# Moving the row sums of two pre-norms inside the fifth weight unit in a hybrid decoder trunk

## The edit

In the mixing input, norm_sum moves into the unit `head`, ahead of its fifth step (k = 4), in both layers; before, it stood ahead of that unit in layer 0 and behind it in layer 1. The turning follows unit `head + 1`, where `head` is 3 in layer 0 and 4 in layer 1: one unit later than before in layer 0, behind the same unit in layer 1. In the FFN, norm_sum moves from behind the fifth unit (i = 4) to ahead of that unit's fifth step.

```diff
+SUM_STEP = 4
...
                     pe.wait_ge(consts_loaded, 16)
-                    if layer:
-                        project("in", head, tiles(h_hi), tiles(h_lo))
-                        head += 1
-                    norm_sum("mix_pre")
+                    def sum_inside(k):
+                        if k == SUM_STEP:
+                            norm_sum("mix_pre")
+
                     for m in range(head, IN_FM):
-                        project("in", m, tiles(h_hi), tiles(h_lo))
-                        if m == head:
+                        project("in", m, tiles(h_hi), tiles(h_lo), before=sum_inside if m == head else None)
+                        if m == head + 1:
                             pe.wait_ge(rstd_ready, count(rstd_ready, layer, 1))
...
                     for p in range(2, FT):
                         for i in (2 * p, 2 * p + 1):
-                            if i == 5:
-                                norm_sum("ffn_pre")
...
                             wait_split(pe, layer, U_FF + i)
                             for k in range(KT):
+                                if i == 4 and k == SUM_STEP:
+                                    norm_sum("ffn_pre")
                                 mm = gate_up_step(i, k)
                             mm.then_inc(unit_used, 1)
```

## The program it belongs to

```python
for l in range(DEPTH):
    h = rms_norm(x, norm_mix_pre[l])
    parts = jnp.split(h @ w_in[l], splits, axis=-1)   # MLA, mLSTM, dilated attention inputs
    ...
    x = x + rms_norm(y @ w_out[l], norm_mix_post[l])
    h = rms_norm(x, norm_x_pre[l])
    x = x + rms_norm(memory_cross_attention(h, mem_n, ...), norm_x_post[l])
    h = rms_norm(x, norm_ffn_pre[l])
    y = swiglu(h, w_gate_up[l], w_down[l])            # (silu(g) * u) @ w_down
    x = x + rms_norm(y, norm_ffn_post[l])
```

## The kernel as it stood

| what | value |
|---|---|
| median of 3 runs (lowest to highest) | 1653.46 us (1652.97 to 1655.12) |
| the profiled execution's own time / its span | 1652.96 us / 1651.2 us |
| TensorE busy | 1582.8 us, 96% |
| VectorE / ScalarE busy | 54% / 44% |
| TensorE waiting for a w_lo (L1412), whole span | 10.6 us in 5 waits |
| TensorE waiting for o_gate (L1475) | 3.6 us in 2 waits |
| granted TensorE clock, 861 to 869 us and 888.5 to 896 us | 0.79 and 0.77 |
| granted TensorE clock, 40 to 48 us and 492 to 500 us | 1.00 and 1.00 |

### Profiler output for the unedited kernel

How to read it: one execution, slowest core, us unless ns; L and a number is a source line. 1 busy time by engine, 2 the same in 40 slices (tenths; PEclk the granted TensorE clock), 3 DMA queues, 4 the chain that set the end, 5 groups by cost and what they waited for, 6 DMA issues and landing times.

```text
span 1651.2 us, 18993 instructions
## 1 busy us (share of the span) xinstructions
PE 1582.8 (96%) x7428; PEld 1242.7 (75%) x7428; DVE 896.1 (54%) x1384; ACT 720.6 (44%) x1216; POOL 20.1 (1%) x26
## 2 busy tenths in 40 slices
PE   6999899999999999999999989999999999999996
PEld 5776568976778888888777655788867788888884
DVE  4866645845375555542278666458445555555322
ACT  4634644624444444432255356456244444444320
POOL 0000010000000000000000001000000000000000
PEclk9999999999999999999999999999999999999998
DMA  6221003520322333333322210135202323233221
GB/s 233 90 77 46 20 5 130 185 92 24 95 84 90 94 98 102 90 102 92 100 77 77 64 52 1 65 123 158 90 27 76 102 90 102 96 96 102 90 90 51
DMA packets 38536, 143.45 MB, mean 87 GB/s; under 512 B 4272, under 2 KB 4400, under 8 KB 37936
## 3 DMA queue, kind: packets, MB, share of 16 engines
q1 hardware_dynamic: 38448, 142.25, 26.9%
HBM read 140.13 MB, written 2.10 MB: 86 GB/s over the span
## 4 chain that ended last, share of the span: by engine, by line
PE 87%; DVE 6%; ACT 4%; issue 2%; DMA 1%; SPq 0%; DVEq 0%; ACTq 0%
PE bank L566 24%; PE bank L568 23%; PE bank L567 23%; PE bank L847 2%; PE bank L877 2%; PE bank L955 2%; PE bank L945 2%; PE bank L653 1%; PE bank L864 1%; PE bank L654 1%; PE bank L657 1%; PE bank L787 1%; ACT w_hi L1024 1%; PE bank L776 1%; DVE w_lo L1412 1%
## 5 line engine op out<-in xcount | busy, mean ns | idle before, releaser
L1412 DVE TENSOR_TENSOR w_lo<-raw,w_hi 128x1024 fp32r<-128x1024 f32 x254 | 310.5, 1225 | 389.4 <-ACT w_hi L1024 387.0
L566 PE MATMUL bank<-h_hi,w_hi 128*128 128x512 f32 x1216 | 484.6, 399 | 21.9 <-DVE w_lo L1412 10.6
L567 PE MATMUL bank<-h_lo,w_hi 128*128 128x512 f32 x1216 | 475.6, 391 | 0.0
L568 PE MATMUL bank<-h_hi,w_lo 128*128 128x512 f32 x1216 | 475.4, 391 | 0.0
L1024 ACT ACTIVATE w_hi<-raw 128x1024 fp32r<-128x1024 f32 x254 | 266.0, 1051 | 188.1 <-DMA raw<-w_in 181.1
L566 PEld LDWEIGHTS bank<-h_hi,w_hi 128*128 128x128 f32 x1216 | 229.4, 189 | 80.9 <-issue 23.2
L567 PEld LDWEIGHTS bank<-h_lo,w_hi 128*128 128x128 f32 x1216 | 229.6, 189 | 50.2 <-issue 3.4
L568 PEld LDWEIGHTS bank<-h_hi,w_lo 128*128 128x128 f32 x1216 | 229.5, 189 | 48.3
L566 PE MATMUL bank<-a_hi,w_hi 128*128 128x512 f32 x352 | 137.1, 389 | 0.0
L568 PE MATMUL bank<-a_hi,w_lo 128*128 128x512 f32 x352 | 137.0, 389 | 0.0
L567 PE MATMUL bank<-a_lo,w_hi 128*128 128x512 f32 x352 | 136.9, 389 | 0.0
(11 more groups left out here) (215 smaller groups left out, 2017.5 us busy)
## 6 DMA issues: line engine op xcount, KB each, us to landing
raw<-w_in SPq DMA_DIRECT2D x254, 512.0 KB, 3.6
x<-x_in SPq DMA_DIRECT2D x4, 512.0 KB, 8.2
mem<-mem_in SPq DMA_DIRECT2D x2, 1024.0 KB, 4.9
out<-x SPq DMA_DIRECT2D x4, 512.0 KB, 2.6
consts<-c_in SPq DMA_DIRECT2D x1, 1600.0 KB, 12.9
mem_sq<-mem_in SPq DMA_DIRECT2D x1, 1024.0 KB, 16.3
gains<-g_in SPq DMA_DIRECT2D x1, 80.0 KB, 3.6
```

What stands on the lines that cost most here:

```text
L566: pe.matmul(out_ap, l_hi, r_hi, start=start, stop=False)
L567: pe.matmul(out_ap, l_hi, r_lo, start=False, stop=False)
L568: return pe.matmul(out_ap, l_lo, r_hi, start=False, stop=stop)
L1412: dve.tensor_tensor(w_lo[:, s, :], raw[:, s, :], w_hi[:, s, :].bitcast(F32), ALU.subtract)\
```

## Timing with the edit

Run time stayed within half a per cent, down by 0.39%.

The changed kernel takes 1647.13 us in the median of 6 runs (1645.97 to 1650.59), the kernel before 1653.57 us in 6 runs (1652.47 to 1655.38): ratio 0.9961, 95% interval 0.9949 to 0.9974, 6.4 us less.

What follows compares the result with a forecast made beforehand. TensorE, busy for 96% of the span, was taken to set the end, so only its waits could move. -4.7 - 2.7 + 1.0 = -6.4 us gave 1647.1 us, range 1644.9 to 1650.0.

Steps and rivals of the forecast that it cites:

- -4.7 for the FFNs: FFN, both layers: sum 2.7 us earlier, so TensorE's 2.33 us idle time for the seventh unit's split closes; -4.7 us.
- -2.7 for layer 1: Mixing input, layer 1: sum 2.7 us earlier; VectorE's chain to the last o_gate is the bound, giving -2.7 us.
- +1.0 for layer 0: Mixing input, layer 0: sum 2.7 us later; the fifth unit's split behind rstd ends at 41.4 us, costing 1.0 us.
- the arrival of weights: Rival: weights' arrival holds the splits, nothing won, layer 0's wait adds low clock; about +2.7 us, 1656 us; slower 0.03.
- VectorE's later start: Mixing input, layer 0: VectorE's delay from the later sum is taken up by its later idle time; no cost added.

## Review

### Why the prediction was right, and where its terms were off

The change moves three sums of squares on TensorE: in both FFNs and in the mixing input of layer 1 by half a weight unit earlier, in the mixing input of layer 0 by half a unit later. The time fell by 6.4 us, from 1653.57 to 1647.13 us (ratio 0.9961, interval 0.9949 to 0.9974). The prediction said -6.4 us, from -4.7 for the FFNs, -2.7 for layer 1 and +1.0 for layer 0. The mechanism was right in each part, but two terms were too small, and they point in opposite directions; that the total met the median to a tenth is in part luck.

- **The main cause is the FFN.** ScalarE and VectorE make the parts w_hi and w_lo of each weight unit (its split). It was said that the split of the seventh unit stands in their queues behind the row factor rstd, which comes out of the sum, and that TensorE's 2.33 us of idle time there would vanish in both layers. It did: in the changed kernel that unit starts with no idle time before it. With only the FFN sum moved the kernel took 1647.85 us beside 1653.65 us, ratio 0.9967 (0.9955 to 0.9978). With half the shift, 1.36 us, 0.98 us of idle time remained and each FFN gained 1.3 to 1.4 us instead of 2.7: the wait follows the sum one for one.
- **The FFN term was mis-sized.** The two FFNs were priced at their shown idle time, 4.7 us; between fixed products each became 2.7 us shorter, 5.4 us together. The idle time is counted from the modelled end of the last product. In the kernel before, the gap from start to start was 2.72 us (491.23 to 493.95 us) where 0.23 us is the rhythm, so 2.5 us; most of the rest shows as a first product that takes longer behind the gap (0.31 us to the next start) and a small delay at the eighth unit.

```profile
491.23 0.39 PE L568 MATMUL bank<-h_hi,w_lo 128*128 128x512 f32 x1
...
493.95 0.47 PE L566 MATMUL bank<-h_hi,w_hi 128*128 128x512 f32 x1 [2.33 <-DVE w_lo L1412]
```

- **It was not the arrival of weights.** With the seventh unit split ahead of rstd and the sum in its old place, its w_lo was made 26.2 us after the FFN's first product instead of 34.7 us. The gap moved to the eighth unit (1.98 us), and the time did not change beyond its interval (1653.49 beside 1653.65 us). The Trainium skill, page "PSUM — Partial Sum Buffer", section "Engine vs sequencer instructions", has it that the queues of ScalarE and VectorE are strictly first in, first out; these traces agree: VectorE stands idle up to its first operation with rstd, 7.64 us before the change and 4.89 us after it (first and last line below), and takes the seventh unit's w_lo only behind that (second line), although the weights had come.

```profile
487.59 0.69 DVE L1818 TENSOR_TENSOR sq<-bank,rstd 128x512 f32<-128x512 f32 x1 [7.64 <-ACT rstd L1067]
...
492.58 1.23 DVE L1412 TENSOR_TENSOR w_lo<-raw,w_hi 128x1024 fp32r<-128x1024 f32 x1
```

```profile
487.47 0.69 DVE L1822 TENSOR_TENSOR sq<-bank,rstd 128x512 f32<-128x512 f32 x1 [4.89 <-ACT rstd L1071]
```

- **Layer 1 was right in cause and size.** In the mixing input, VectorE's chain from rstd to the last o_gate (the last bank that it empties before TensorE's next products), and not TensorE's own gaps, was called the bound: -2.7 us. With this sum moved alone the stretch up to the product after o_gate was 62.15 us against 64.88 before, and the kernel took 1651.52 beside 1653.65 us. Where the clock happened not to fall behind TensorE's first gap (in the trace with only the sum of layer 0 moved), TensorE came earlier and idled 4.48 us instead of 2.82, and the stretch was 64.90 us all the same.
- **Layer 0 was right in cause, too small in size.** The later rstd was to hold the fifth unit's split and cost 1.0 us. From the sum to the product after o_gate it cost 1.3 us, and this change alone took 1655.23 beside 1653.65 us. With that one split put ahead of rstd in the changed kernel the stretch went back to 43.60 us, against 43.64 before and 44.95 changed. That VectorE's later start would be taken up was right too, as this shows. The forecast left out that a gap costs more than its shown idle time: 1.02 us were shown before the fifth unit, but from start to start the gap was 1.41 us (39.89 to 41.30 us) where 0.22 us is the rhythm, so 1.2 us, and the unit behind it took 5.70 us up to the turning (the eight tiny products that bring the row norms into a column) instead of 5.53 us.
- **The sum of the parts.** Measured between products: -5.4 - 2.7 + 1.3 = -6.8 us. The medians of the three parts run alone add up to -5.8 - 2.1 + 1.6 = -6.3 us, the whole gave -6.4 us; the interval of the whole is 4 us wide, so 0.4 us cannot be told apart. Low-clock stretches behind the FFN's gaps can add to its gain: there was none in the trace of before, but there was one behind 2 of the 4 such gaps in the traces with only a mixing sum moved, for 1.3 and 1.5 us. How much of the medians that makes is not shown.

The profiled execution gained only 2.4 us of span (1651.2 to 1648.8 us). It is the longest run of the changed kernel, and the difference is low clock, as worked out in the last section.

### What to carry to other kernels

An engine off the critical path that waits for a value takes everything queued behind it along: look for idle time of the helper engines before a reduction's result, and issue that reduction as soon as its inputs are ready, in the middle of a long run of products if need be. Moving one item of the queue ahead helps only if the next item behind the same wait isn't needed right after (it brought 1.3 us in the mixing input of layer 0, and 0.4 us where the FFN's gap was 2.33 us). Where two engines take turns waiting, price a change by the chain that ends last: closing a gap of the other one only lengthens its next gap. Price a gap from start to start of the products around it: both gaps here cost 0.3 to 0.4 us more than the idle time shown.

### What the runs showed of the hardware

Low-clock stretches of TensorE come and go behind the same gaps. Windows over the same work (times, busy time of each engine, granted clock, DMA share, GB/s), the first of layer 0 and the second of layer 1, in the kernel before and in the changed one:

```profile
142.00:151.00 9.00, 6.96 (x24) 3.83 (x25) 5.04 (x8) 3.25 (x8) 0.00 (x0) 1.00 0.00 0
...
994.00:1001.00 7.00, 5.83 (x33) 3.03 (x35) 5.66 (x21) 5.19 (x18) 0.00 (x0) 1.00 0.00 0
```

```profile
143.00:152.00 9.00, 6.79 (x16) 3.08 (x16) 4.46 (x8) 3.43 (x8) 0.00 (x0) 0.81 0.00 0
...
993.00:1000.00 7.00, 6.34 (x27) 3.20 (x27) 4.37 (x16) 4.68 (x17) 0.00 (x0) 0.76 0.00 0
```

The gaps of TensorE ahead of these stretches are the same in both (0.78 and 1.97 us), yet the clock was 1.00 in one trace and 0.81 and 0.76 in the other: stretches at the lower level, 1.2 instead of 2.4 GHz. They made the same work 1.55 and 1.64 us longer (143.75 to 152.01 against 142.57 to 149.28 us; 993.66 to 1029.30 against 995.17 to 1029.17 us). Together with 1.3 us behind o_gate in layer 1 (888.57 to 951.78 us against 891.37 to 953.29 us) they make 4.5 us, and -6.8 + 4.5 us is about the 2.4 us by which the span fell. The Trainium skill, page "TensorE: Matmul & The Clock Gate", section "What's actually happening", says of a kernel's start that the number of products at the low clock changes from run to run. These traces show the like in the middle of the kernel: behind the same o_gate wait in layer 1, 8 products ran slow in the kernel before (gap 2.82 us), 13 with only the FFN sum moved (2.90 us), and 6 with only the mixing sum of layer 1 moved (3.64 us). In a kernel whose runs spread by up to 6 us, effects of 1 us are read from distances inside a trace.
